# Output products split around the last mixer, the first softmax moved forward, and the step tables of the expert stage shifted

## The edit

The output products of tiles 0 and 1 are split by input slice: slices 0 to 5 (`EARLY`) are taken from the moment the fourth mixer's rounds are over, slices 6 and 7 (`LATE`) after it is finished. The output weights 0 to 5 are loaded ahead of the rounds' end, 6 and 7 when `d_rk` is signalled, `yD` moves to another place for that, and the residual and modulation rows are loaded before most of the query weights. `transposed_rows` of the four tiles move in TensorE's order, and `softmax_exp(0)` moves in ScalarE's order from tile 2's scores to between tile 1's queries. The file of mask levels is signalled with the parameters (its lines are left out below). The step tables are shifted: no routing of other tiles in the first 24 steps, then 3, 6 and 5 operations a step, and gates from step 86 instead of 62.

```diff
--- before.py
+++ after.py
@@ -48,7 +48,7 @@
 PRODUCT_LAG = 2
 ROUTE_ORDER = (0, 2, 3, 1)
 QUERY_ORDER = (0, 1, 2, 3)
-GATES_FROM = 62
+GATES_FROM = 86
 
 
 def gate_blocks_after(i):
@@ -61,9 +61,10 @@
     return range(i * NBLK // 61, min((i + 1) * NBLK // 61, NBLK))
 
 
-EXPS_AT = {0: 2, 10: 3, 37: 1}
-DOTS_AT = {1: 0, 8: 1, 18: 2, 28: 3, 39: 4, 46: 5, 54: 6, 61: 7}
-GATE_DOTS_AT = {11: 8, 27: 9, 43: 10, 59: 11}
+EXPS_AT = {10: 2, 25: 3, 42: 1}
+SCORE_DOTS_AT = {(2, 2): 0, (3, 1): 1}
+DOTS_AT = {6: 2, 16: 3, 26: 4, 36: 5, 43: 6, 50: 7, 58: 8}
+GATE_DOTS_AT = {3: 9, 19: 10, 35: 11, 51: 12}
 
 
 COL_TILES = ([(128 * j, "a") for j in range(4)] + [(OFF_B + 128 * j, "u") for j in range(2)]
@@ -245,7 +246,7 @@
         SAs = [at(105 + d, 256) for d in range(2)]
         Zst = [at(107 + d, 2, P) for d in range(2)]
         T1 = [at(109 + d, 2, P) for d in range(2)]
-        yD = at(32, NLAT, 256)
+        yD = at(5, NLAT, 256)
         gD = at(116, 2, SEQ)
         bon = at(120, 2, SEQ)
         Dsq = at(100, NLAT, 256)
@@ -266,7 +267,7 @@
         qT = [at(kb, 16, P) for kb in (92, 32, 88, 32)]
         ytmp = at(188, 512)
         osq = at(112, D)
-        s_tile = [at(kb, PH, 2, P) for kb in (116, 48, 59, 67)]
+        s_tile = [at(kb, PH, 2, P) for kb in (116, 67, 59, 48)]
         gS = [at(kb, HALF, 2 * P) for kb in (32, 124)]
         ring = [at(kb, D) for kb in (96, 100, 112)]
         rows_in = [at(kb, D) for kb in (21, 25, 104, 108, 116, 194)]
@@ -283,7 +284,7 @@
             [at(first, *shape)] + [at(other, *shape)] * 3 for first, other, shape in (
                 (190, 76, (2, 256)), (192, 78, (2, 256)), (194, 80, (4, P)), (196, 86, (2, P)),
                 (197, 87, (PH, 2, 16)), (44, 82, (4, 16, 16))))
-        accS = [at(kb, D) for kb in (120, 13, 168, 172)]
+        accS = [at(kb, D) for kb in (120, 5, 168, 172)]
         gate2 = at(124, D)
         rowF = at(128, D)
         hfin = [at(132 + 4 * i, D) for i in range(NLAT)]
@@ -781,33 +782,48 @@
                     for d in range(2):
                         corner_second(q, d)
 
+            out_bank = {}
+
+            def mixed_out(i, q, some):
+                first, final = 0 in some, KT - 1 in some
+                if first:
+                    out_bank[i, q] = take(pe, f"o{i}{q}", (2 * i + q) % 4)
+                for k in some:
+                    last = mm(bank(out_bank[i, q]), yT[:, k, i * P:(i + 1) * P], w_o[:, k, q * 512:(q + 1) * 512],
+                              k == 0, k == KT - 1)
+                if final:
+                    give(last, out_bank[i, q])
+
+            EARLY, LATE = range(KT - 2), range(KT - 2, KT)
+
             pe.wait_ge(sem("d_rk"), 1)
             for t in range(2):
-                b = take(pe, f"bon{t}", t)
+                b = take(pe, f"bon{t}", 4 + t)
                 give(mm(bank(b), mat(BLK), rkA[:, t, :]), b)
-                b = take(pe, f"gate{t}", 2 + t)
+                b = take(pe, f"gate{t}", 6 + t)
                 give(mm(bank(b), g2s[:, t * P:(t + 1) * P], Dsh[:, 8, CTX:]), b)
+            pe.wait_ge(sem("y_done"), 3)
+            pe.wait_ge(sem("w_out"), 16)
+            mixed_out(0, 0, EARLY)
+            mixed_out(0, 1, range(2))
             pe.wait_ge(sem("d_gn"), 1)
             for t in range(2):
                 b = take(pe, f"db{t}", 4 + t)
                 for i in range(NLAT):
                     last = tr(bank(b)[:, i * P:(i + 1) * P], yD[:, i, t * P:(t + 1) * P])
                 give(last, b)
-
-            pe.wait_ge(sem("w_out"), 16 * 3)
+            mixed_out(0, 1, range(2, KT - 2))
+            mixed_out(1, 0, EARLY)
             pe.wait_ge(sem("y_done"), 4)
-            def mixed_out(i):
-                for q in range(2):
-                    b = take(pe, f"o{i}{q}", (2 * i + q) % 4)
-                    for k in range(KT):
-                        last = mm(bank(b), yT[:, k, i * P:(i + 1) * P], w_o[:, k, q * 512:(q + 1) * 512],
-                                  k == 0, k == KT - 1)
-                    give(last, b)
+            pe.wait_ge(sem("w_out_d"), 16)
+            mixed_out(0, 0, LATE)
+            mixed_out(0, 1, LATE)
+            mixed_out(1, 0, LATE)
 
             def transposed_rows(i):
                 pe.wait_ge(sem("f_ready"), i + 1)
                 for q in range(2):
-                    b = take(pe, f"ft{i}{q}", 4 + q)
+                    b = take(pe, f"ft{i}{q}", (4, 4, 0, 2)[i] + q)
                     for j in range(4):
                         k = 4 * q + j
                         last = tr(bank(b)[:, j * P:(j + 1) * P], f_tok[i][:, k * P:(k + 1) * P])
@@ -830,28 +846,33 @@
                     last = mm(bank(b)[:, hh % 4 * P:(hh % 4 + 1) * P], qT[i][:, hh, :], keysT[:, hh % 2, :])
                 give(last, b)
 
-            def all_scores(i):
+            pe.wait_ge(sem("keys"), 32)
+            mixed_out(1, 1, EARLY)
+            transposed_rows(0)
+            mixed_out(1, 1, LATE)
+            pe.wait_ge(sem("fT_ready"), 2)
+            for n in range(4):
+                queries(0, n)
+            for n in range(4):
+                scores(0, n)
+            for i in (2, 3):
+                for q in range(2):
+                    mixed_out(i, q, range(KT))
+            transposed_rows(1)
+            pe.wait_ge(sem("fT_ready"), 4)
+            for n in range(4):
+                if n == 2:
+                    transposed_rows(2)
+                    transposed_rows(3)
+                queries(1, n)
+            for n in range(4):
+                scores(1, n)
+            pe.wait_ge(sem("fT_ready"), 2 * NLAT)
+            for i in (2, 3):
                 for n in range(4):
                     queries(i, n)
                 for n in range(4):
                     scores(i, n)
-
-            pe.wait_ge(sem("keys"), 32)
-            mixed_out(0)
-            mixed_out(1)
-            transposed_rows(0)
-            pe.wait_ge(sem("fT_ready"), 2)
-            all_scores(0)
-            mixed_out(2)
-            mixed_out(3)
-            transposed_rows(1)
-            pe.wait_ge(sem("fT_ready"), 4)
-            all_scores(1)
-            transposed_rows(2)
-            transposed_rows(3)
-            pe.wait_ge(sem("fT_ready"), 2 * NLAT)
-            for i in (2, 3):
-                all_scores(i)
 
             def expert_dots(m):
 
@@ -984,18 +1005,20 @@
             sp.dma_start(mod_dram[:, 7 * 512:8 * 512], mod_row[1][0:1, :]).then_inc(sem("mod_saved"), 16)
             sp.wait_ge(sem("mod_saved"), 16 * 8)
             sp.wait_ge(sem("d_prep"), 2)
-            ld(w_o[:, 1:6, :], A["w_out"][:, 1:6, :], "w_out")
+            ld(w_o[:, 0:6, :], A["w_out"][:, 0:6, :], "w_out")
             sp.wait_ge(sem("d_rounds"), 1)
-            for hh in range(8):
+            for hh in range(2):
                 ld(wq[:, hh, :, :], A["wq"][hh], f"wq{hh // 8}")
-            sp.wait_ge(sem("y_done"), 4)
-            ld(w_o[:, 0:1, :], A["w_out"][:, 0:1, :], "w_out")
-            ld(w_o[:, 6:8, :], A["w_out"][:, 6:8, :], "w_out")
+            sp.wait_ge(sem("d_rk"), 1)
+            ld(w_o[:, 6:8, :], A["w_out"][:, 6:8, :], "w_out_d")
+            full(sp, "gate1")
+            for t in range(2):
+                sp.wait_ge(bank_free[use_of[f"bon{t}"][0]], owed_at[f"bon{t}"])
+            sp.wait_ge(sem("h_saved"), 16 * NLAT)
+            ld(hL, h_dram.rearrange("(i p) d -> p i d", p=P), "h_load")
             ld(modBn.rearrange("p n c -> p (n c)"), mod_dram[:, 0:6 * 512].partition_broadcast(P), "mod_b")
             ld(rowG, A["ffn_g"], "mod_b")
-            sp.wait_ge(sem("h_saved"), 16 * NLAT)
-            ld(hL, h_dram.rearrange("(i p) d -> p i d", p=P), "h_load")
-            for hh in range(8, 16):
+            for hh in range(2, 16):
                 ld(wq[:, hh, :, :], A["wq"][hh], f"wq{hh // 8}")
 
             for i in range(NLAT):
@@ -1139,7 +1162,7 @@
                             signal("c_L")
 
             e.wait_ge(sem("pads"), 1)
-            e.wait_ge(sem("params"), 16 * 7)
+            e.wait_ge(sem("params"), 16 * 8)
             for j, (_, part) in enumerate(COL_TILES):
                 b = full(e, f"p{j}")
                 if part == "a":
@@ -1334,14 +1357,6 @@
                 free(b)
                 signal("q_ready")
 
-            def all_scores(i):
-                for n in range(4):
-                    queries(i, n)
-                for n in range(4):
-                    scores(i, n)
-                    if (i, n) == (2, 1):
-                        softmax_exp(0)
-
             def softmax_exp(i):
                 e.wait_ge(sem("top_ready"), ROUTE_ORDER.index(i) + 1)
                 a.step(act(egate, top16, ACT.Exp))
@@ -1376,18 +1391,31 @@
                 one_hot_e2(n)
 
             ffn_std(0)
+            transposed_rows(0)
             ffn_std(1)
-            transposed_rows(0)
-            all_scores(0)
+            for n in range(4):
+                queries(0, n)
+            for n in range(4):
+                scores(0, n)
```

(36 more changed lines are left out.)

## The computation

```python
def peer_ffn(f, wq, k1, k2, u_tab, v_tab):
    ...
        q = (fb @ wq).reshape(PEER_BLOCK, PEER_HEADS, 2, PEER_DK // 2)
        s1 = jnp.einsum('thd,kd->thk', q[:, :, 0], k1).astype(jnp.float32)
        s2 = jnp.einsum('thd,kd->thk', q[:, :, 1], k2).astype(jnp.float32)
        v1, i1 = lax.top_k(s1, PEER_TOPK)
        v2, i2 = lax.top_k(s2, PEER_TOPK)
        ...
        top, pos = lax.top_k(cand, PEER_TOPK)
        idx = jnp.take_along_axis(cand_idx, pos, axis=-1)
        gate = jax.nn.softmax(top, axis=-1)
        act = jax.nn.gelu(jnp.einsum('thkd,td->thk', u_tab[idx], fb)) * gate
        return jnp.einsum('thk,thkd->td', act, v_tab[idx])

def reference(...):
    ...
        h = h + m[:, 2] * (jnp.concatenate([y_a, y_b, y_c, y_d], -1) @ w_out[i])
        f = modulate(rmsnorm(h, norm_ffn_g[i]), m[:, 3], m[:, 4])
        h = h + m[:, 5] * peer_ffn(f, peer_wq[i], peer_k1[i], peer_k2[i], peer_u[i], peer_v[i])
    return rmsnorm(h, final_g)
```

## Baseline

| | |
|---|---|
| time, median of three runs | 2101.67 us |
| the profiled execution | 2086.53 us, span 2084.7 us |
| TensorE (PE) busy | 1837.9 us, 88% |
| VectorE (DVE) busy | 1372.0 us, 66% |
| ScalarE (ACT) busy | 529.7 us, 25% |
| GpSimd (POOL) busy | 642.9 us, 31% |
| bytes moved | 477.66 MB, of them 268.47 MB by the indirect DMAs |

### Its profile

The page is one execution under the profiler, slowest core; times in us unless marked ns, Lnnn a source line. Parts: engine busy times, 40 slices in busy tenths (PEclk is TensorE's granted clock), DMA queues, the critical chain, the costliest instruction groups (busy, mean ns, idle before and its releaser), DMA issues.

```text
span 2084.7 us, 29114 instructions
## 1 busy us (share of the span) xinstructions
PE 1837.9 (88%) x11204; PEld 1283.5 (62%) x11204; DVE 1372.0 (66%) x2785; ACT 529.7 (25%) x1179; POOL 642.9 (31%) x518
## 2 busy tenths in 40 slices
PE   5799989965889868899997998999999999969991
PEld 2366756214878837599886887988855555424440
DVE  2380753666444432918999999888778787656678
ACT  1401321522322311112101135455445444000000
POOL 0000000000000000003265654666656666645553
PEclk9899899987999979999998999999999999989996
DMA  9121010431000070006798998999999999999996
GB/s 390 42 66 51 31 41 21 182 122 52 2 3 3 3 282 11 21 31 217 263 386 292 410 382 282 373 376 370 366 364 363 377 376 367 393 408 404 409 408 227
DMA packets 126841, 477.66 MB, mean 229 GB/s; under 512 B 14304, under 2 KB 15200, under 8 KB 123632
## 3 DMA queue, kind: packets, MB, share of 16 engines
q0 software_dynamic: 73728, 268.47, 33.9%
q1 hardware_dynamic: 52976, 207.34, 26.5%
HBM read 469.45 MB, written 6.31 MB: 228 GB/s over the span
## 4 chain that ended last, share of the span: by engine, by line
PE 54%; DVE 21%; DMA 13%; ACT 6%; issue 4%; POOL 2%; SPq 1%; DVEq 0%; ACTq 0%; POOLq 0%
PE psum L367 53%; DMA arena<-in_peer_v,idxG 5%; DMA arena<-in_peer_u,idxG 5%; DVE arena L2024 3%; DVE arena L2038 2%; DMA arena<-in_peer_ut 2%; POOL arena L1429 2%; DVE arena L1557 1%; DVE arena L1757 1%; DMA arena<-in_pos 1%; ACT arena L1078 1%; DVE arena L1758 1%; DVE i L1896 1%; SPq L924 1%; DVE i L1884 1%
## 5 line engine op out<-in xcount | busy, mean ns | idle before, releaser
L367 PE MATMUL psum<-arena 64*64 64x64 f32 (+7 forms) x10986 | 1809.8, 339 | 181.3 <-DVEq L1451 42.4
L367 PEld LDWEIGHTS psum<-arena 128*128 128x128 f32 (+3 forms) x10986 | 1258.9, 176 | 726.3 <-issue 474.4
L1429 POOL DMA_INDIRECT arena<-in_peer_u,idxG x256 | 295.7, 1155 | 1110.9 <-DVEq L1451 942.4
L1429 POOL DMA_INDIRECT arena<-in_peer_v,idxG x256 | 346.6, 1354 | 301.4 <-DVE arena L2038 254.0
L2038 DVE SCALAR_TENSOR_TENSOR arena<-arena 128x1024 f32<-128x1024 f32 x254 | 325.1, 1280 | 57.8 <-DMA arena<-in_peer_v,idxG 52.1
L2024 DVE CUSTOM_DVE_ANT_0 arena<-arena 128x1024 f32<-128x1024 f32 x256 | 312.2, 1220 | 55.6 <-DMA arena<-in_peer_u,idxG 55.1
L1366 ACT ACTIVATE arena<-iota,arena 128x128 f32<-128x128 f32 x512 | 162.4, 388 | 99.5 <-PE psum L367 99.0
L1981 DVE TENSOR_TENSOR arena<-iota,arena 128x256 f32<-128x256 f32 x128 | 54.2, 424 | 88.2 <-PE psum L367 88.0
L1358 ACT ACTIVATE arena<-psum 128x512 f32<-128x512 f32 x64 | 37.0, 597 | 232.7 <-PE psum L367 232.6
L1353 ACT ACTIVATE arena<-arena 128x16 f32<-128x16 f32 x16 | 3.4, 213 | 360.8 <-DVE arena L2024 360.8
L1371 ACT ACTIVATE arena<-arena 128x512 f32<-128x512 f32 x128 | 92.4, 722 | 4.1
(11 more groups left out here) (214 smaller groups left out, 820.5 us busy)
## 6 DMA issues: line engine op xcount, KB each, us to landing
arena<-in_peer_ut SPq DMA_DIRECT2D x128, 512.0 KB, 6.6
arena<-in_peer_v SPq DMA_DIRECT2D x128, 512.0 KB, 6.8
arena<-in_ada_w SPq DMA_DIRECT2D x16, 1024.0 KB, 5.2
arena<-in_w_in SPq DMA_DIRECT2D x25, 512.0 KB, 3.4
arena<-in_ada_w SPq DMA_DIRECT2D x4, 2048.0 KB, 14.1
arena<-in_wq SPq DMA_DIRECT2D x16, 512.0 KB, 13.2
h_scratch<-arena SPq DMA_DIRECT2D x8, 512.0 KB, 6.3
arena<-in_peer_u,idxG POOLq DMA_INDIRECT x256, 7.8
```

The source lines that it names most:

```text
L367: return pe.matmul(o, l, r, start=start, stop=stop, **k)
L1429: e.indirect_dma_start(rows_in[row % ROWS_IN], None, table, bass.IndirectOffsetOnAxis(ap=idxG[:, tile, c:c + 1], axis=0))\
```

## Timing with the edit

Run time went down by 2.4%.

The changed kernel takes 2046.18 us (median of four runs, 2039.28 to 2057.41) where the kernel before takes 2103.43 us (four runs); the ratio is 0.9756, with a 95% interval of 0.9718 to 0.9793.

A forecast was written before the change was run, and what follows sets the result against it. From the mixers' end on, TensorE and, nearly equally, the DMA engines were taken as the limit. An earlier start (22 us), shorter tail (21) and returned waits (14) made 57 us off 2101.67: about 2045 us, between 2020 and 2075.

The forecast's parts named there:

- The first queries 22 us sooner, and all of TensorE's later work with them: Where the mixers end: 18 of 32 output products run early, first queries at about 774 us instead of 796.
- Moved forward, the exponential costs nearly no wait, and the gathers start 67 us sooner: Tile 0's routing: VectorE's 45.8 us wait for ScalarE's exponential nearly goes, so gathers start some 22 + 45 = 67 us sooner.
- The end hangs on TensorE, and the tail shortens by 21 us: Kernel's end: gathers 67 us ahead finish first, and the tail behind TensorE's last product shortens by 21 us or so.
- Lighter gathers should give back 14 of 29 us of waits: Expert stage: of TensorE's 13.0 us lost to ScalarE and 15.6 us under full DMA, about half returns, 14 us.
- the way to end slower: Denser early gathers slow table loads, later gates hold TensorE's gate blocks: 50 us of waits, about 2110 us; chance of slower 0.02.
- 25 us of a stop of VectorE at the last expert dots: Gates beginning 24 rows later may stop VectorE some 25 us at the last expert dots, delaying only gathers with slack.

## Afterwards

### Why the prediction came out right in its sum, and where a step of it missed

The forecast was 2045 us, from 22 us for TensorE's earlier start, 21 us for a shorter tail once the gathers are no longer last, and 14 us given back by waits. Measured were 2046.18 us.

Below, the common point is the end of the last mixer's last round of products, 733.0 us in the trace before and 744.1 us after. The 11 us between them come from the granted clock ahead of anything that the change moves: it was 0.90 instead of 1.00 from 550 to 600 us, and the last 56 matmuls of the rounds took 12.18 us at a clock of 0.50 instead of 6.44 us at 1.00.

**Main cause, shown by undoing each part.** The change gains by two earlier starts. With the output products and their weight loads put back alone the kernel took 2071.02 us (ratio 0.9872 against 0.9756 of the change): they are worth 24 us by the medians (15 by the two traces, from the common point). With tile 0's exponential put back alone it took 2086.05 us (0.9952): that is worth 41 us (34 by the traces). With both put back, and the shifted tables kept, it took 2107.98 us (1.0042 with an interval of 1.0019 to 1.0065, 60 us over the change), so all the rest of the change together is no gain without the two early starts. Each of these prices is good to some 10 us either way. The shifted step tables have no gain of their own that could be measured: with the tables of before and both early starts it took 2040.86 us (0.9713, its interval overlapping that of the change).

**"The first queries 22 us sooner, and all of TensorE's later work with them": the first half right, the second not.** From the common point the first queries came 25 us sooner (782.4 us against 796.46 in the traces) and the first pair of expert dots 30.5 us, since a hole of 8.83 us before tile 1's queries shrank too. But the last pair came only 10.6 us sooner (1511.7 us against 1511.2 in the traces). Most of the lead was spent, in good part on waits for VectorE. The early products paid all the same, because the output products also lead to tile 0's routing: with them late, the first gather came at 904.6 us instead of 881.4, VectorE was late by about as much, and the waits stayed (15.5 and 17.9 us against 16.8 and 17.6).

**"Moved forward, the exponential costs nearly no wait, and the gathers start 67 us sooner": right.** They started 62 us sooner, at 881.4 instead of 943.6 us (73 us from the common point), and VectorE's wait for the exponential, 45.8 us before, is gone from the trace. In the kernel before, the exponential waited behind copies that themselves waited for TensorE, with ScalarE busy for 3.15 of the 20 us from 920 to 940 us. The Trainium skill, "TensorE: Matmul & The Clock Gate", section "Architectural detail: the array is 16× 32×32, not 1× 128×128", says that ScalarE's and VectorE's queues are strict FIFO; the trace agrees, with VectorE's wait of 45.8 us for work that ScalarE had time for.

**"The end hangs on TensorE, and the tail shortens by 21 us": the first half right, the size too small for this pair of traces, the cause only in part.** TensorE's last product is at 2034.07 us, 15.6 us before the end; before, 46.4 us lay between. That is 31 us, since the final sums of tiles 0 and 1 also left the tail. But it was not the earlier start that brought the gathers in first, as the forecast had it. With the step tables of before and both early starts they started as early (880.7 us) and were last again, issued until 2012.3 us of a span of 2041.8, while TensorE was done at 1993.7. The shifted tables let them run ahead, and TensorE paid for that: from 940 to 1600 us it waited 39.6 us for VectorE and ScalarE with them and 12.6 us without.

**"Lighter gathers should give back 14 of 29 us of waits": this step failed.** The 13.0 us wait for ScalarE did vanish. The wait of 15.6 us under a full DMA stayed at 15.4 us. And new waits came that I had named only as the way to end slower: 16.8 us for the third routing, which VectorE reached late after 24 steps without routing and 16 with three operations each, and 17.6 us for gate factors against 9.2 us before. From 940 to 1600 us TensorE's waits for VectorE and ScalarE rose from 23.1 us to 39.6 us. With routing at 6 operations a step from step 24 on and nothing else but ScalarE's exponentials moved to suit, the first wait vanished, the second grew to 25.4 us, and the time stayed (2042.06 us). With the gates begun at step 78 as well, the two fell to 14.7 us together and the kernel took 2030.24 us (ratio 0.9668), 18 us under the change. So VectorE's order of work is the cause of these waits. I had also feared 25 us of a stop of VectorE at the last expert dots: from 1420 to 1700 us its waits do not differ (53.0 us after, 52.3 before, for gate blocks).

So the agreement within 2 us is luck in part. From the common point the traces give 46 us: 10.6 at the last pair of expert dots, 4.7 from there to TensorE's last product, and 31 in the tail. The forecast had 22, 14 and 21 in these places, 57 in all: too much where the waits are, too little in the tail. The medians differ by 55 to 57 us; the other 10 us or so, one profiled run of each kernel cannot place.

**What stays open.** The wait of 15 to 16 us of TensorE in the second half of the second table, which ends near 1866 us before and after, stood in every trace (15.0 to 15.8 us), at the place where the last rows are loaded between ring loads. That those loads make it wasn't tried. Nor was it tried whether tables between those of before and those of the change, with the products and the exponential early, do better than the 2030.24 us found. The new places of the transposes and of the residual and modulation rows were not undone alone. Nor were the two groups of gathered dots that ScalarE takes ahead of the first pair, where TensorE waited 7.1 us for it.

### What to carry to other kernels

A short operation on an engine with little to do can still cost 41 us by its place in that engine's order; look for waits of a busy engine on an idle one's queue. When two chains of work start from the same point, undo one part at a time before giving the gain to either: here two thirds of TensorE's lead were gone by the middle of the trace (30.5 us at the first pair, 10.6 at the last), and undoing the early products still cost 15 us in the trace and 24 in the medians. Before two traces are compared, look for a point ahead of the change that both have: here the two traces end 35 us apart, and 46 us apart from such a point, since the clock ahead of it had cost one of them 11 us more. When work is taken off one step of a paced loop, follow who waits for it at the other end: the step tables that ran the gathers far ahead only moved the last place from them to TensorE (2046.18 us with them, 2040.86 without).

### What the runs showed of the hardware

In the kernel before, the stretch from 1840 to 1860 us moved 409 GB/s at a DMA share of 1.03. The Trainium skill, "DMA: Bandwidth & Descriptors", section "Where 436 GB/s comes from", gives 435 GB/s as the ceiling of the fabric and about 358 GB/s as the limit of HBM for each core, half of what two cores have between them, and says that this side binds for transfers between HBM and SBUF. The 409 GB/s of this kernel, which runs on one core, lie under the first and above the second, so the second did not bind here.

Runs of one unchanged kernel on one chip took from 2090.61 to 2107.7 us, and the mean granted clock of the two was 0.940 and 0.933. Differences of under some 17 us between single runs of this kernel say nothing of a change. In the traces of eight kernels with the same work of TensorE up to there, the last round of products ended between 733.0 and 752.5 us; its 56 matmuls took 6.4 us in two of them, at a granted clock of 1.00, and 11.2 to 12.2 us in the other six.
